# Delta rule: where the next stage's projections stand among the steps of a chunked recurrence

**Profile.** The page is one execution under the profiler, slowest core; times in us unless marked ns, Lnnn a source line. Parts: engine busy times, 40 slices in busy tenths (PEclk is TensorE's granted clock), DMA queues, the critical chain, the costliest instruction groups (busy, mean ns, idle before and its releaser), DMA issues.

```text
span 1577.0 us, 30031 instructions; the slowest of 8 cores (1564.9 to 1577.0 us)
## 1 busy us (share of the span) xinstructions
PE 1435.5 (91%) x9476; PEld 839.2 (53%) x9476; DVE 1006.1 (64%) x1802; ACT 791.5 (50%) x1942; POOL 300.4 (19%) x298
## 2 busy tenths in 40 slices
PE   3889878888888999999889999999999999999997
PEld 2557635555555455556545555554545545554543
DVE  4688827887887577878832323334776655665668
ACT  4586636666666788888741333334312311320345
POOL 2223245554553000000002212212001000000000
PEclk9898869999998999999989999999999999999999
DMA  8600220121114414221592202219624123314125
GB/s 164 155 22 2 32 42 20 37 54 29 32 39 74 95 54 99 64 81 56 123 198 83 66 28 81 67 41 199 212 41 54 20 33 42 48 20 54 21 41 200
DMA packets 94291, 111.31 MB, mean 71 GB/s; under 512 B 6382, under 2 KB 77550, under 8 KB 94070
## 3 DMA queue, kind: packets, MB, share of 16 engines
q0 software_dynamic: 44768, 37.28, 16.7%
q1 hardware_dynamic: 47556, 71.27, 14.3%
q10 hardware_dynamic: 1816, 0.85, 0.2%
HBM read 115.62 MB, written 31.04 MB: 93 GB/s over the span
## 4 chain that ended last, share of the span: by engine, by line
PE 69%; DVE 8%; issue 5%; ACT 4%; POOL 0%; DVEq 0%; DMA 0%; ACTq 0%; POOLq 0%; SPq 0%
PE pb L113 67%; PE pb L116 2%; DVE Sb L130 1%; ACT on L119 1%; DVE P L122 1%; DVE gtmp L122 1%; DVE tm L122 1%; DVE khT L122 1%; ACT L119 1%; DVE vn L122 1%; ACT A L119 1%; ACT vb L119 0%; DVE obT L122 0%; ACT fE L119 0%; DVE A0b L130 0%
## 5 line engine op out<-in xcount | busy, mean ns | idle before, releaser
L113 PE MATMUL pb<-hT,wsl 128*128 128x416 bf16 (+3 forms) x2336 | 415.4, 340 | 8.6 <-DVE cv L130 7.5
L113 PEld LDWEIGHTS pb<-hT,wsl 128*128 128x128 bf16 x2336 | 232.0, 102 | 181.3 <-issue 19.9
L119 ACT ACTIVATE preF<-pb 128x416 f32<-128x416 f32 x110 | 56.5, 523 | 277.5 <-PE pb L113 277.5
L113 PE MATMUL pb<-wsl,aT 128*128 128x512 bf16 (+1 forms) x748 | 164.4, 381 | 0.5 <-DVE aT L122 0.5
L122 DVE TENSOR_TENSOR x<-x,pb 128x512 f32<-128x512 f32 (+1 forms) x136 | 93.3, 686 | 57.1 <-PE pb L113 55.7
L130 DVE SCALAR_TENSOR_TENSOR cv<-pb,pq,cv 128x384 f32<-128x384 f32 (+4 forms) x216 | 107.3, 564 | 23.4 <-ACT cv L119 23.3
L113 PEld LDWEIGHTS pb<-wsl,aT 128*128 128x128 bf16 (+1 forms) x748 | 72.6, 98 | 91.5 <-issue 6.8
L122 DVE TENSOR_TENSOR aT<-gu,pb 128x416 bf16<-128x416 bf16 x110 | 61.9, 585 | 89.1 <-PE pb L113 53.0
L130 DVE SCALAR_TENSOR_TENSOR cvf<-preF,pw,cvf 128x2064 f32<-128x2064 f32 x44 | 104.2, 2368 | 4.6
L113 PE MATMUL pb<-hT,wfl 128*128 128x416 bf16 x320 | 75.8, 389 | 9.7 <-PEq L766 5.7
L122 DVE TENSOR_TENSOR sB<-pb,sB 128x416 f32<-128x416 f32 x40 | 23.6, 590 | 80.6 <-ACT sB L119 80.6
(11 more groups left out here) (329 smaller groups left out, 2818.6 us busy)
## 6 DMA issues: line engine op xcount, KB each, us to landing
wsl<-w_ffn_in POOLq DMA_DIRECT2D x22, 512.0 KB, 7.7
xst<-xp SPq DMA_DIRECT2D x16, 512.0 KB, 12.3
Sg<-sg SPq DMA_DIRECT2D x16, 512.0 KB, 4.5
ng_s<-Sgn SPq DMA_DIRECT2D x16, 512.0 KB, 3.2
x1d<-xr SPq DMA_DIRECT2D x16, 512.0 KB, 4.9
x<-x1d SPq DMA_DIRECT2D x16, 512.0 KB, 15.8
xr<-xp SPq DMA_DIRECT2D x15, 512.0 KB, 4.0
y_p<-preF SPq DMA_DIRECT2D x15, 512.0 KB, 2.7
```

Of the source, the lines that this page charges most:

```text
L113: return pe.matmul(out, lhsT=lhsT, rhs=rhs, start=first, stop=last)
L119: return act.activation(out=out, in_=in_, func=func, **kw)
```

**Timings so far.**

| what | value |
|---|---|
| median of 3 runs | 1577.88 us (1575.86 to 1758.96) |
| the profiled execution: time, span of its slowest core | 1578.58 us, 1577.0 us |
| TensorE busy | 1435.5 us, 91% of the span |
| VectorE, ScalarE, GpSimd busy | 1006.1, 791.5, 300.4 us |
| 190 to 530 us (delta rule): TensorE busy, granted clock | 280.91 of 340 us, 0.90 |
| 530 to 800 us (GLA): the same | 251.37 of 270 us, 0.97 |
| 800 to 1570 us (output projections, ConvFFN): the same | 752.42 of 770 us, 1.00 |

**Reference program.**

```python
h = rmsnorm(x, norm_mix)
(qa, ka, va, za, ba, aa, qb, kb, vb, rb, lrb, gate_a, gate_b) = split(h @ w_in)
# first mixer: gated delta rule, in chunks, a recurrence over S
M = where(strict, (k * beta) @ k.T * decay, 0);  T = inverse(eye + M)
u = T @ (v * beta);  w = T @ (k * beta * exp(G));  v_new = u - w @ S
o = (q * exp(G)) @ S + (q @ k.T * decay) @ v_new
S = S * exp(gl) + (k * exp(gl - G)).T @ v_new
# second mixer: GLA, needs its own projections of the same h
lg_b = log_sigmoid(lrb @ w_gk2 + b_gk) / 16
o_b, s_b = _gla_chunked(qb, kb, vb, lg_b, s_b0)
x = x + (sigmoid(gate_a) * (o_a @ w_a_out) + sigmoid(gate_b) * (o_b @ w_b_out)) @ w_o
# then the ConvFFN and a final rmsnorm
```

**Change tried.** All 45 units now stand three a step in steps -1 to 13, and the five units of the low-rank input come before the k units. Steps -3 and -2 have none. The low-rank input is complete by step 13, so the products that follow from it are put into steps 14 and 15: `pe_pd` and its three ScalarE operations in step 14, the gate product `pe_z(0)` in step 14 (in bank 7 and no longer in bank 1), and the decode values' first product `("v", 17, 0)` in step 15. The two banks of the GLA stage's projections swap their turns. The waits follow the new order.

```diff
-        fill_units = [(cc, s) for cc in range(9) for s in range(5)]
-        fill_at = {}
-        for i in range(45):
-            if i < 6:
-                step, place = i // 3 - 3, i % 3
-            elif i < 20:
-                step, place = (i - 6) // 2 - 1, 2 * ((i - 6) % 2)
-            else:
-                step, place = (i - 20) // 3 + 7, (i - 20) % 3
-            fill_at[(step, place)] = i
+        fill_units = [(cc, s) for cc in (0, 1, 2, 3, 8, 4, 5, 6, 7) for s in range(5)]
+        fill_at = {(i // 3 - 1, i % 3): i for i in range(45)}
...
-                    pool.wait_ge(p_fl, 40)
+                    pool.wait_ge(p_fl, 45)
...
-            if i % 20 == 0 and cc < 8:
-                pe.wait_ge(ld_fl, 16 * (i // 20 + 1))
+            if i == 0:
+                pe.wait_ge(ld_fl, 16)
+            if i == 25:
+                pe.wait_ge(ld_fl, 32)
...
         def pe_delta_last():
             pe_wS(16)
-            pe_z(0)
             pe_oT(15)
             pe_offv(16)
             pe_dec_bc(15)
-            pe_fill_g(("v", 17, 0))
             pe_kvo(16)
...
                 pe_fill(step, 0)
+                if step == 14:
+                    pe_pd()
+                if step == 15:
+                    pe_fill_g(("v", 17, 0))
...
-                if U == 16:
-                    pe_pd()
                 if inv:
                     pe_square(Q, 1)
                 pe_fill(step, 1)
+                if step == 14:
+                    pe_z(0)
...
         def act_delta_last():
             act_A(16, 3)
-            act_fill(15, 0)
             act_oT(14)
+            act.wait_ge(d_atm, 17)
+            act_v(17)
             act_A(16, 4)
...
             act_norm_o(15)
-            act_pd(0)
             act_dec_ks(15)
-            act_pd(1)
-            act_pd(2)
-            act_lt(0)
             act_oT(15)
-            act_v(17)
...
                 act_fill(step, 0)
+                if step == 14:
+                    for i in range(3):
+                        act_pd(i)
...
                 act_fill(step, 2)
+            act_lt(0)
             act_delta_last()
...
         def fill_bank(f):
-            return PB[3 + 4 * (fill_no[f] % 2)]
+            return PB[7 - 4 * (fill_no[f] % 2)]
...
         def z_bank(t):
-            return PB[0] if t else PB[1]
+            return PB[0] if t else PB[7]
```

More of the change, by code:

```diff
@@ L1779, in pe_z @@
             else:
-                pe.wait_ge(a_vb, 17)
-                pe.wait_ge(d_kbg, 17)
+                pe.wait_ge(b_ad, 1)
             if t == 1:
@@ L1803, in pe_khT @@
             if t == 0:
-                pe.wait_ge(b_ez, 1)
+                pe.wait_ge(a_vb, 17)
+                pe.wait_ge(d_kbg, 17)
             if t >= 3:
@@ L1887, in pe_fill_g @@
                 pe.wait_ge(ld_v0, 16)
+                pe.wait_ge(b_ez, 1)
+            else:
                 pe.wait_ge(a_off, 16)
-            else:
-                pe.wait_ge(b_ad, 1)
             if f[0] == "v":
```

**Outcome.** The edit saved 0.57% of the run time.

The changed kernel takes 1568.37 us (median; 1566.22 at best) against 1577.88 us before: a ratio of 0.9943, 95% interval 0.9922 to 0.9964. That is 9.5 us, half of the 18.5 us forecast. Some runs had a die at a lower clock and took 1600 us and more; they are left out of the ratios.

A forecast was written before the change was run, and what follows sets the result against it. Start-up was taken as bound by a chain of short products, steady steps not by TensorE, the end and stages behind by TensorE. 11 + 3 + 3 + 1.5 = 18.5 us off 1577.9 gave about 1560 us, range 1551 to 1570.

The forecast's parts named there:

- The start-up, forecast at 11 us: Steps -3 and -2: removing six projections from the chain of short products wins five at about 2.2 us net, 11 us.
- A third projection in a steady step costs nothing: Steady delta-rule steps: a third projection is free, and two slow steps return to about 17.2 us, 3 us won.
- The end, forecast at 4.5 us: Last steps and tail: gate and value products move into waits, 3 us; less work in the step before last, 1.5 us.
- The way to the other side: Low clock: start gains only 3 us, three projections behind cost 1.4 us more each, last two steps lose 5; 1584 us.
- The stages behind start earlier by what is won, so it stays won: Stages behind the delta rule: bound by TensorE, they start earlier by the time won and lose none of it.

**Why the prediction had the direction right and the size wrong.**

The kernel got faster, and 1568.4 us lies inside the forecast range of 1551 to 1570 us, but near its end: 18.5 us were forecast and 9.5 us came. The main cause of what came is the start. Six projections of the next stage had stood in the two start-up steps, ahead of short products that other engines waited for; without them the start-up takes 30.4 and not 40.3 us (means of the cores). A kernel with only this start, and the end as before, took 1566.0 us, all of the gain; one with only the end of the change took 1581.8 us, a ratio of 1.0029 (1.0010 to 1.0047), slower than before. The main cause of what did not come is TensorE's clock in the last two steps and the tail: it spent 10.2 us at the low level there before and 21.8 us after (means of the cores), and that end took 1.6 us more where 4.5 us less had been forecast. A second part, 3.9 us, was lost in the stages behind. The range held the time by 1.6 us, with a term of the wrong sign in the sum.

**The start-up, forecast at 11 us: right in kind, 9.9 us in fact.** Five projections at 2.2 us were counted as the net cost in the chain. With the six put back into the changed kernel the start-up took 39.7 us again. The 9.9 us are 1.65 us for each of the six.

**A third projection in a steady step costs nothing: right.** Step 1 takes 17.2 us with 13.4 us of TensorE work before and with 14.7 us after. The steps that had fewer and had lost the clock (0.82 and 0.83) are back at 1.00. Steps 0 to 13 give 2.7 us together (244.2 to 241.4), 3 were forecast.

**The end, forecast at 4.5 us: the step that failed.** It said that the gate product and the value product move out of a stretch where TensorE is busy without a gap and into steps whose waits take them, and that the step before last gets shorter for having less work. In fact steps 14 and 15 and the tail went from 41.4 to 43.0 us, 1.6 us longer. The tail did lose work, but a TensorE that is 100% busy was not a TensorE at full speed: the tail before ran at a granted clock of 0.77. The sum priced the products at that low level (the gate product took 1.9 us in the tail and takes 1.03 us in step 14) and as if the rest of the stretch would keep its pace. The change put two smaller products in place of two projections of step 14 and left its third place empty, and it lengthened the wait of step 15 from 1.6 to 2.6 us. The clock then fell inside step 14, in its second half, and again at the wait of step 15. On the slowest core step 15 ran at 0.78 (0.98 before) and the tail at 0.60, and a value product of 1.89 us took 2.6 and 3.2 us; its tail took 14.0 us as before, where the mean of the cores went from 14.3 to 12.9 us.

What shows that it is the clock for the most part, and not a chain of waits through the other engines: eight unused products in the empty place of step 14 brought step 15 from 12.35 to 10.66 us, although the clock still fell in step 14, since the low stretch ended sooner (6.9 and not 10.3 us on one core); with the waits of step 15 and the tail filled as well, the tail ran at 1.00 and took 11.2 us on all eight cores, with twelve products more than in the changed kernel, which needs 12.9 us. The whole stage took 311.0 us, against 314.8 with the change and 325.9 before. Filling only some of the waits moved the low stretch on and did not end it: with the wait of step 15 partly filled (1.2 us of 2.6 left) and those of the tail left, step 15 took 10.2 us at 1.00 but the tail 14.9 us. In that tail 1.3 us were longer waits for VectorE, so the chain through the other engines has a share too. Which of the smaller changes in step 14 lets the clock fall there was not tried one by one and stays open.

The Trainium skill, "TensorE: Matmul & The Clock Gate", Part 1, says that the throttled state is the default and that activity releases it; the rows agree, 0.60 in a tail with waits ahead of it and 1.00 in one without. The same page, under "A second HAM failure mode: psum-queue depth-cycling", tells of a kernel whose frequent short idle times between groups of products make the clock swing between its two levels; the waits here are 0.4 to 2.6 us, and the trace agrees.

The way to the other side that was named (the emptied steps leave TensorE at the low clock, the last two steps lose 5 us, 1584 us in all) named the mechanism at both ends, and it acted at one. At the end it came true: the last two steps are 3.0 us longer (27.1 to 30.1 us). At the start the granted clock did fall, from 0.73 to some 0.63 on most cores, but over a start-up that was 10 us shorter: the time at the low level was 23 us before and 22 us after (means of the cores), and no cost is seen.

**"The stages behind start earlier by what is won, so it stays won": not all of it.** Of the 11.1 us won in the delta rule, 3.9 us were lost behind it (means of the cores): 1.4 us in GLA, 3.0 us between GLA and the first down projection, less 0.5 us in the rest. On four of the cores a part of the loss in GLA is a drop of the clock that was not there before: they spend 20.5 us of the stage at the low level instead of 17.1, and take 290.2 us. The other four stay at 17.1 us and still take 289.0 us, against 288.2 before; that part is not explained. These are the same 20 us of the stage on a core of the first kind, before and after:

```profile
728.80:748.80 20.00, 19.23 (x125) 11.42 (x122) 16.11 (x34) 16.69 (x41) 0.00 (x0) 1.00 0.17 54
```

```profile
717.00:737.00 20.00, 19.69 (x115) 11.56 (x114) 15.05 (x32) 16.36 (x40) 0.00 (x0) 0.91 0.17 54
```

The second loss is a wait of TensorE for the first weights of the feed-forward part, 0.7 to 4.8 us on five cores (0.9 us on one core before), with another low stretch of the clock behind it on four of them. On the slowest core it is this (us in total, times, longest), and the first six loads of these weights land in 25.2 us there and in 19.8 us before (medians):

```profile
PE pb L113 <- DMA wsl<-w_ffn_in: 4.8, 1, 4.8
```

Both came with the end of the change: the kernel with the start alone took 288.2 and 349.3 us in these two stretches, against 288.2 and 349.0 us before, and the one with the end alone 290.2 and 351.2 us. But the new order and the swapped banks do not bring them by themselves: the changed kernel with unused products in steps 14 and 15 has both, and it took 288.0 and 349.8 us. These are single profiled executions, and the cause stays open; where TensorE stands, and at which level, when a wait or a load comes is possible and not shown.

**What to carry to other kernels.**

- Price a product that moves out of a saturated stretch by the clock of that stretch, and ask what it leaves behind: here a step with less in its places was followed by some 11 us more at the low level, which cost more than the moved products were worth. Look at the granted clock in windows of one step, not at the busy share.
- Put work of a later stage where a step has slack (here a third projection in every steady step), not in a start-up of short dependent products, where six of them held the chain up by 9.9 us.
- Compare stages from a common mark and over all cores. The slowest core of one execution had lost 8 us ahead of the change, and its rows alone would have said that the change won 20 us up to the first `wza` product.

**What the hardware showed that was not expected.**

- The same instructions took two times, by the level that the core happened to be at. In the tail of the changed kernel two cores of one execution show 11.9 us at 0.71 and 13.8 us at 0.60:

```profile
487.20:499.10 11.90, 10.88 (x63) 6.41 (x63) 7.84 (x30) 4.57 (x24) 2.31 (x2) 0.71 1.05 150
```

```profile
489.10:502.90 13.80, 12.78 (x63) 7.25 (x63) 7.78 (x30) 4.67 (x24) 2.30 (x2) 0.60 1.06 150
```

- Busy time falls with the clock's rise, so it is no measure of work: TensorE is busy for 12.78 us in the second of these rows and for 10.88 us in the first, with the same 63 products.
- Filling waits with products that nobody reads made the stage 3.8 us shorter than the changed kernel's. Filling a part of them moved the low stretch to the next waits (step 15 at 1.00, the tail at 0.67), and the sum of the three was then 42.8 us against 43.0.
